# Chunked attention with the softmax weights divided before they are turned, and the value products made transposed

**Profile.** How to read it: one execution, slowest core, us unless ns; L and a number is a source line. 1 busy time by engine, 2 the same in 40 slices (tenths; PEclk the granted TensorE clock), 3 DMA queues, 4 the chain that set the end, 5 groups by cost and what they waited for, 6 DMA issues and landing times. The chain is left out here.

```text
span 1941.1 us, 30515 instructions; the slowest of 8 cores (1926.8 to 1941.1 us)
## 1 busy us (share of the span) xinstructions
PE 1855.1 (96%) x12224; PEld 932.3 (48%) x12224; DVE 980.5 (51%) x1908; ACT 798.6 (41%) x1551; POOL 197.1 (10%) x410
## 2 busy tenths in 40 slices
PE   2999999799999999999999999999999999999998
PEld 1554444344444444444555445555455554554443
DVE  0566656332433333322665546755577547775532
ACT  3544555222222222234454444555445535444311
POOL 2011112001111011011010110000200002000100
PEclk8999999899999999999999999999999999999999
DMA  9958989956777879559679898524665347532841
GB/s 178 190 146 178 224 193 197 214 103 129 129 121 152 131 141 218 97 185 203 128 159 150 200 286 216 173 92 166 228 240 176 122 155 257 186 131 103 288 174 60
DMA packets 85493, 330.86 MB, mean 170 GB/s; under 512 B 7652, under 2 KB 7782, under 8 KB 69480
## 3 DMA queue, kind: packets, MB, share of 16 engines
q1 hardware_dynamic: 53720, 235.05, 36.6%
q0 software_dynamic: 31632, 93.85, 32.1%
HBM read 384.98 MB, written 63.44 MB: 231 GB/s over the span
## 5 line engine op out<-in xcount | busy, mean ns | idle before, releaser
L803 PE MATMUL ps<-hT,slot 128*128 128x512 bf16 x4512 | 1020.6, 381 | 6.2 <-DMA slot<-wunits 5.7
L803 PEld LDWEIGHTS ps<-hT,slot 128*128 128x128 bf16 x4512 | 426.3, 98 | 505.1 <-issue 22.0
L836 PE MATMUL ps<-slot,act 128*128 128x512 bf16 x1840 | 416.7, 381 | 4.3 <-DVE tres L1240 2.5
L1053 ACT ACTIVATE P<-z,stats 128x640 bf16<-128x640 f32 x256 | 211.9, 828 | 340.9 <-DVE stats L1270 276.4
L836 PEld LDWEIGHTS ps<-slot,act 128*128 128x128 bf16 x1840 | 175.1, 98 | 207.3 <-issue 6.9
L1035 ACT ACTIVATE th<-ps 128x512 f32<-128x512 f32 x198 | 116.7, 590 | 311.1 <-PE ps L803 307.8
L1240 DVE TENSOR_TENSOR tres<-ps,G 128x512 f32<-128x512 f32 x144 | 99.3, 691 | 270.5 <-ACT junk L1025 232.9
L1193 DVE SCALAR_TENSOR_TENSOR th<-th,ps 128x512 f32<-128x512 f32 x198 | 135.7, 685 | 191.6 <-ACT th L1035 191.3
L1270 DVE CUSTOM_DVE_ANT_0 z<-ps,bias 128x640 f32<-128x640 f32 x256 | 209.0, 817 | 33.8 <-PE ps L879 19.3
L1025 ACT ACTIVATE junk<-ps 128x512 bf16<-128x512 f32 x144 | 85.8, 596 | 234.3 <-PE ps L836 232.0
L1278 DVE COPY PT<-ps 128x640 bf16<-128x640 bf16 x256 | 124.5, 486 | 114.1 <-PE ps L891 113.8
(11 more groups left out here) (83 smaller groups left out, 1139.8 us busy)
## 6 DMA issues: line engine op xcount, KB each, us to landing
slot<-wbf SPq DMA_DIRECT2D x96, 1024.0 KB, 7.4
x<-x SPq DMA_DIRECT2D x139, 512.0 KB, 6.1
slot<-wunits POOLq DMA_DIRECT2D x28, 1024.0 KB, 19.1
wbf<-wlater POOLq DMA_DIRECT2D x23, 1024.0 KB, 15.9
bias<-bias_t SPq DMA_DIRECT2D x64, 320.0 KB, 4.7
slot<-wlater POOLq DMA_DIRECT2D x16, 1024.0 KB, 18.3
x<-xa SPq DMA_DIRECT2D x28, 512.0 KB, 12.0
x<-wunits POOLq DMA_DIRECT2D x24, 512.0 KB, 7.7
```

Source lines behind the costliest of these rows:

```text
L803: ins = e.matmul(ps[:, bank, :], lhsT=W[:, kc, c0:c0 + 128], rhs=hT[:, kc, :], start=(kc == 0), stop=(kc == KC - 1))
L836: ins = e.matmul(ps[:, bank, :], lhsT=lhsT, rhs=W[:, j - j0, :], start=(j == 0), stop=(j == last - 1))
L1053: e.activation(out=self.P[:, i % 3, :], in_=self.z[:, i % 2, :], func=AF.Exp, bias=self.st(96 + i % 3), scale=-1.0, accum_out=self.st(104 ...
```

**Starting point.**

| what | value |
|---|---|
| time, median of 3 runs | 1949.52 us |
| the profiled execution: its own time | 1942.92 us |
| the profiled execution: span of its slowest core | 1941.1 us |
| TensorE matmul busy | 1855.1 us (96%) |
| VectorE busy | 980.5 us (51%) |
| ScalarE busy | 798.6 us (41%) |
| granted TensorE clock, mean of that core | 0.988 |
| turns of P (L891) | 113.2 us busy, 1,280 matmuls |
| value products (L906) | 79.1 us busy, 1,280 matmuls |
| bias and maximum on VectorE (L1270) | 209.0 us busy, 256 instructions |

**Computes.**

```python
def one_chunk(args):
    n, qc = args
    kb = lax.dynamic_slice_in_dim(k_pad, n * CHUNK, BAND, axis=1)
    vb = lax.dynamic_slice_in_dim(v_pad, n * CHUNK, BAND, axis=1)
    scores = jnp.einsum("bqhd,bkhd->bhqk", qc, kb).astype(jnp.float32) + bias[None]
    valid = key_slot >= (LEFT_CHUNKS - n) * CHUNK
    scores = jnp.where(valid[None, None, None, :], scores, NEG_INF)
    p = jax.nn.softmax(scores, axis=-1).astype(vb.dtype)
    return jnp.einsum("bhqk,bkhd->bqhd", p, vb)

out = lax.map(one_chunk, (jnp.arange(n_chunks, dtype=jnp.int32), q_chunks))
out = out.transpose(1, 0, 2, 3, 4).reshape(b, s, d)
return out @ w_out
```

**Modification.** The scale by the reciprocal of the row sum moves from the context to P itself (`share`, one per step, ahead of the turns). The value products take V as weights and the turned P as moving data, and write the context transposed; `norm` and `tc` go. The scores of the second head of a pair lie 896 columns after the first's, where it was 640. Two tables also change: the first late adaLN unit of FFN tile 0 stands at j = 8 in place of 2, and some weights of the first FFN go to other slots.

```diff
-LATE_AT = ((2, 13, 16, 19), (2, 7, 12, 17), (2, 7, 12, 17), (2, 7, 12, 17))
+LATE_AT = ((8, 13, 16, 19), (2, 7, 12, 17), (2, 7, 12, 17), (2, 7, 12, 17))
...
+        if 1 <= i < n + 1:
+            o.append(("share", t, i - 1))
...
-                o.append(("norm", t, (i - 3) // 8))
-        if i >= 4 and (i - 4) % 8 == 7:
-            o.append(("tc", t, (i - 4) // 8))
+                o.append(("ctx", t, (i - 3) // 8))
...
-                s = name[2]
+                s = name[2] if name[2] < 7 else name[2] + 2
             else:
-                s = 11 + 2 * name[2] + name[3] if name[3] < 2 else 15 + name[2]
+                s = (13, 14, 15, 7, 8, 16)[3 * name[2] + name[3]]
...
-        return self.ps[:, bank:bank + 3, :].rearrange("p a b -> p (a b)")[:, i % 2 * 640:i % 2 * 640 + 640]
+        return self.ps[:, bank:bank + 3, :].rearrange("p a b -> p (a b)")[:, i % 2 * 896:i % 2 * 896 + 640]
...
-            for h2, c0, c1 in ((0, 512, 640), (1, 384, 640), (0, 0, 512), (1, 0, 384)):
+            for h2, c0, c1 in ((0, 512, 640), (1, 128, 640), (0, 0, 512), (1, 0, 128)):
...
-            w.wait_ge(self.exp_done, (t, i))
+            w.wait_ge(self.share_done, (t, i))
...
-            c0 = (2 * qb + h % 2) * 64
+            r0 = h % 2 * 64
             for j in range(5):
                 kb = qb + j
-                rhs = self.V[:, (t - 1) % 2 if kb < NB else t % 2, kb % NB, h * 64:(h + 1) * 64]
-                ins = e.matmul(ps[:, PV1[0], c0:c0 + 64], lhsT=self.PT[:, i % 2, j * 128:(j + 1) * 128], rhs=rhs, start=(j == 0), stop=(j == 4))
-            ins.then_inc(mm.sem, mm.add(item))
-
-        def turn_ctx(item):
-            _, t, hp = item
-            w.wait_ge(self.norm_done, (t, hp))
-            bank = bank_of(item, MAIN1)
-            for qb in range(NB):
-                ins = e.transpose(out=self.psb(bank)[:, qb * 128:(qb + 1) * 128], in_=self.pair[:, hp % 2, qb * 128:(qb + 1) * 128], identity=self.ident[:])
+                lhsT = self.V[:, (t - 1) % 2 if kb < NB else t % 2, kb % NB, h * 64:(h + 1) * 64]
+                ins = e.matmul(ps[r0:r0 + 64, PV1[0], qb * 128:(qb + 1) * 128], lhsT=lhsT, rhs=self.PT[:, i % 2, j * 128:(j + 1) * 128],
+                               start=(j == 0), stop=(j == 4))
             ins.then_inc(mm.sem, mm.add(item))
...
-            w.wait_ge(mm, item)
-            e.copy(out=self.ctxT[:, hp, :], in_=self.psb(bank[item])[:, 0:512]).then_inc(self.ctx_done.sem, self.ctx_done.add((t, hp)))
+            w.wait_ge(mm, ("pv", t, 8 * hp + 7))
+            e.copy(out=self.ctxT[:, hp, :], in_=ps[:, PV1[0], :]).then_inc(self.ctx_done.sem, self.ctx_done.add((t, hp)))
...
-        def norm(item):
-            _, t, hp = item
-            c = 104 + 8 * (hp % 2)
-            w.wait_ge(self.exp_done, (t, 8 * hp + 7))
-            e.reciprocal(out=self.st(c + 16, 8), in_=self.st(c, 8)).then_inc(self.sum_inv.sem, self.sum_inv.add((t, hp)))
-            w.wait_ge(self.sum_inv, (t, hp))
-            w.wait_ge(mm, ("pv", t, 8 * hp + 7))
-            if hp >= 2:
-                w.wait_ge(mm, ("tc", t, hp - 2))
-            e.tensor_tensor(out=self.pair[:, hp % 2, :].rearrange("p (h d) -> p h d", d=64), in0=ps[:, PV1[0], :].rearrange("p (h d) -> p h d", d=64),
-                            in1=self.st(c + 16, 8).unsqueeze(2).to_broadcast([128, 8, 64]), op=ALU.mult).then_inc(
-                self.norm_done.sem, self.norm_done.add((t, hp)))
+        def share(item):
+
+            _, t, i = item
+            h, qb = step_of(i)
+            c = 104 + 8 * (h // 2 % 2) + 2 * qb + h % 2
+            w.wait_ge(self.exp_done, (t, i))
+            e.reciprocal(out=self.st(c + 16), in_=self.st(c)).then_inc(self.sum_inv.sem, self.sum_inv.add((t, i)))
+            w.wait_ge(self.sum_inv, (t, i))
+            e.tensor_scalar(out=self.P[:, i % 3, :], in0=self.P[:, i % 3, :], scalar1=self.st(c + 16), scalar2=None, op0=ALU.mult).then_inc(
+                self.share_done.sem, self.share_done.add((t, i)))
```

More of the change, by code:

```diff
@@ L563, in declare @@
         self.z = sb("z", [128, 2, 640], F32, at=at + 3840 + 2560)
-        self.pair = sb("pair", [128, 2, 512], BF16, at=at + 3840 + 2560 + 5120)
         self.tres0 = sb("tres0", [128, NB, 512], F32, at=at + 3840 + 2560 + 5120 + 2048)
@@ L652, in signals @@
         self.sum_inv = c("sum_inv")
-        self.norm_done = c("norm_done")
+        self.share_done = c("share_done")
         self.set_done = c("set_done")
@@ L726, in drained @@
             return [(self.PT_done, key[1:])]
-        if kind == "tc":
-            return [(self.ctx_done, key[1:])]
-        return [(self.norm_done, key[1:])]
+        return [(self.ctx_done, key[1:])]
     def pe_program(self):
@@ L946, in pe_program @@
                 values(item)
-            elif kind == "tc":
-                turn_ctx(item)
     def act_program(self):
@@ L1090, in act_program @@
                 exp(item)
-            elif kind == "tc":
+            elif kind == "ctx":
                 ctx(item)
@@ L1333, in dve_program @@
                 copy_pT(item)
-            elif kind == "norm":
-                norm(item)
+            elif kind == "share":
+                share(item)
     def block_free(self, w, key):
@@ L1440, in pool_program @@
         for i in range(len(SECOND)):
-            if i < 17:
-                at = late[i + 4 if i < 14 else 2 * i - 10]
+            if i < 14:
+                at = late[i + 4]
             elif i < 23:
-                at = ("S", 1, 32 + 6 * (i - 17))
+                at = ("S", 1, 24 + 4 * (i - 14))
             else:
```

**Forecast.** The prediction took TensorE as the bound where the change acts, with VectorE second. Its sum was 1941 + 34 - 12 - 14 + 5 = 1954 us; it predicted 1953 us, range 1930 to 1985.

**After the run.** The edit cost 2.7% of the run time.

The changed kernel took 1996.38 us (median of 4 runs, 1992.99 to 1998.12). The kernel before had a median of 1944.35 us over all its runs by then; the ratio is 1.0269, 95% interval 1.0219 to 1.0318. It is slower, by about 52 us, and the time lies outside the predicted range.

The account below looks back on a forecast made before the run.

Parts of the forecast that it names:

- I price the new form as a turn: Value products in the attention: moving 128 columns instead of 64 costs 26 ns more each, 1,280 times, adding 34 us.
- what TensorE gains or loses in columns goes to the time nearly whole: Densest attention stretch: TensorE is busy 39.35 of 40 us, so column changes pass almost fully into the time.
- The turns of the context: Attention: these turns on TensorE go away, giving back 11.6 us in the stretch, 12 us over the kernel.
- The wait at the late adaLN unit: TensorE's 14.1 us wait there disappears, because the unit comes six gate and up pairs later; 14 us back.
- VectorE: Attention: reciprocal and scale add about 0.5 us per step, bringing VectorE to about 38 of 40 us; 5 us stalls allowed.
- The score columns: Moved score columns in the attention: taken at zero, as the number of matmuls stays; up to 10 us may come back.
- The strongest way to slower: Dense attention half: scale takes 0.67 us, VectorE needs 42 of 40 us; about 1995 us. Slower by over 2%: chance 0.13.

**Why the prediction was wrong.**

**The main cause.** The new value products have V as weights, 64 columns wide. In each of the 256 steps they come behind turns of P, with weights 128 wide, and in half of the steps an FFN matmul follows, with weights 128 wide again. Each crossing from one width to the other costs TensorE about 0.09 us: the turns hold it 0.37 in place of 0.28 us until the first value product, and the value products hold it 0.12 us longer before an FFN matmul (0.40 against 0.28 us) than when the same 128 columns move over full weights. In the other half score products follow. Their weights have another shape too (64 x 128), so that this crossing was paid before as well: with full weights the value products hold TensorE 0.38 us before scores, against 0.28 us before an FFN matmul, and with narrow ones 0.40 us. With the change kept and only the weights widened to 128 columns, the kernel took 1965 in place of 1996 us. With the kernel before kept and only its weights narrowed to 64, it took 1986 us, 2% more than before, and its attention 42 us more. So the narrow weights cost 31 us of the 52 by the first kernel, about 38 by the second, and 41 by the intervals.

The Trainium skill has the rule: "TensorEngine Tiling (Array Packing)", Key Properties, says that changing the tiling mode drains TensorE, and its Restrictions say that column tiling turns the fast weight load off. The trace agrees with the first: in the median the first load of the value products starts 2 ns ahead of its matmul, where it ran 54 ns ahead, under the turns, before the change and again with full weights; the first load of the FFN matmuls behind them starts 4 ns ahead, and 54 with full weights; that of the score products, whose weights have a shape of their own, starts 4 ns ahead in all of these kernels. For the second it shows little: in a group of five the first two products start 80 ns apart and the others 56, where with full weights all are 56 apart, so 0.02 us in a step.

**The step that failed: "I price the new form as a turn".** The prediction took 26 ns more for each of 1,280 value products, 34 us. As a price for the columns this was right: with full weights and 128 moving columns five of them take 0.28 us where they took 0.15, which is 27 ns each. But a turn has 128 x 128 weights and the new product 128 x 64, and the shape column of the profile says so. The term put the crossing at nothing; it is some 40 us by the intervals. The premise that what TensorE gains or loses in columns goes to the time nearly whole held for the columns, but TensorE lost as much again without a column more.

**The turns of the context.** The prediction gave back 12 us by busy time. By starts, a group of four was worth 0.145 us from the value products to it and 0.32 us from it to the scores, less the 0.24 us that value products take to scores without it: 0.22 us, 7 us in all. The busy time of so short a group counts the end of its last matmul, which overlaps the next group, and so comes out too high.

**The wait at the late adaLN unit.** The prediction took 14 us as gone. Half of it stayed (7.5 of 14.2 us, medians of the cores), and with the new tables (place of the late unit, slots of weights, times of GpSimd's copies) new waits for weights came into the attention of tile 1: 6.5 us in the changed kernel and 12.8 us with the tables alone (medians of the cores), where there were none. That counts the wait just before the first matmul of the output projection, to which the profile of the changed kernel gives no releaser, and with the tables alone the load of weights. The tables alone made the kernel 9 us slower: taken with what came along, this term had the wrong sign.

**VectorE.** The prediction expected 0.5 us per step and 5 us of stalls. The scale took 386 ns and the reciprocal 158, 0.54 us together. With both left out the attention was 4.5 us shorter, and the kernel took 1997.2 us, no less than with them. This held.

**The score columns.** The second head's scores now lie 896 and not 640 columns behind the first's and are cut at 128, not 384. The prediction took this at zero, with up to 10 us to come back; alone it made the kernel 10 us faster. Scores to FFN matmul fell from 0.55 to 0.45 us. The likely reason is that the last piece, which waits for the first head's first piece, is now 128 and not 384 columns long: in both kernels it starts 0.29 us behind the first score product, and an FFN matmul follows it after 0.27 us before and after 0.16 us now. No run varied that wait alone. The reason given for zero, that the number of matmuls stays the same, does not hold in tile 1: it has 16 more mask matmuls there (88 for 72) and gained nothing.

**The strongest way to slower** was given as 1995 us, by VectorE at its limit. The time came out at 1996, which is luck, as the cause is another: the scale took 0.39 us and not 0.67, and VectorE was busy for 34.5 of the 40 us from 1700 to 1740, where this rival needed 42.

For tiles 2 to 4 the sum now closes to within 2 us, per tile: columns 64 x 0.135 = +8.6, context turns -1.8, scores about -3, crossings 64 x 0.09 + 32 x 0.12 + 32 x 0.02 = +10.2, VectorE about +1; together +15, measured +14.7, +13.2 and +13.9 us. Tile 1 lost 24 us: the scores gave nothing back there, and 6.5 us are the new waits for weights.

**What to carry to other kernels.**

Before swapping the operands of small matmuls, compare the weight shapes of the neighbours on TensorE: a group of narrow weights between full ones is paid at both ends, here 0.2 us around 0.3 us of work. Where the neighbour has yet another shape, its end was paid already. Price short groups from start to start in the timeline; the busy column counts such a gap as busy, and the share of TensorE does not move. When a change brings new tables for loads along with it, time them alone, and look at the DMA share of the stretch that they move work into.

**What the runs showed that I had not expected.**

- TensorE slows down with less to load: weights of 64 instead of 128 columns, all else kept, cost 42 us of the attention over 256 groups.
- Moving one head's scores to another place in PSUM and cutting them at 128 rather than 384 saved 0.10 us of 0.55 in a pair of steps, with the same number of matmuls and columns outside the masked tile 1.
- With the new tables alone, 40 us at a mean granted clock of 0.83 came with two longer waits of TensorE in them, of 1.6 and 4.0 us.
